# Picking VectorE and ScalarE work by the matmul that needs it, and folding norm sums to 64 partitions

## What was changed

Two things. In `arrange`, every operation gets a `need`: the record number of the earliest matmul that depends on it, directly or through other operations and transfers (beyond the last one if there is none). Among ready operations of VectorE and of ScalarE the model takes the smallest `need`; TensorE, GpSimd and SyncE go by `gidx` as before. In `NormJob`, 30 of the 34 jobs that sum on GpSimd get `fold=True`: ScalarE copies each half of the 128 partitions of the sum over to the other half, GpSimd adds that, so that both halves hold the sum of two partitions, the high part is kept in partitions 0 to 63 and the low part in 64 to 127 of one tile, and one matmul with ones adds all of them. The other four jobs (the third group of either layer's mixer, and the first two of layer 1) stay as they were.

```diff
+        for op in reversed(self.ops):
+            op.need = op.gidx if op.eng == "pe" else min((q.need for q in op.succ), default=len(self.ops))
...
-            pend[op.eng].append((t, op.gidx, op))
+            pend[op.eng].append((t, op.need if op.eng in ('dve', 'act') else op.gidx, op.gidx, op))
...
-            pick = min((x for x in pend[e] if x[0] <= t), key=lambda x: (half and not x[2].half, x[1]))
+            pick = min((x for x in pend[e] if x[0] <= t), key=lambda x: (half and not x[3].half, x[1], x[2]))
...
                 A, B = self.A, self.B
-                copy("pool", nhl[:, 0, A:B], sqx[0][:, A:B], ["sqx0"], ["nh"])
-                tt("pool", nhl[:, 1, A:B], sqx[0][:, A:B], nhl[:, 0, A:B], ALU.subtract, ["sqx0", "nh"], ["nl"])
+                if not self.fold:
+                    copy("pool", nhl[:, 0, A:B], sqx[0][:, A:B], ["sqx0"], ["nh"])
+                    tt("pool", nhl[:, 1, A:B], sqx[0][:, A:B], nhl[:, 0, A:B], ALU.subtract, ["sqx0", "nh"], ["nl"])
+                    return
+                for h in range(2):
+                    act(sqx[1][64 - h * 64:128 - h * 64, A:B], sqx[0][h * 64:64 + h * 64, A:B], ACTF.Copy, ["sqx0"], ["sqx1"])
+                tt("pool", sqx[0][:, A:B], sqx[0][:, A:B], sqx[1][:, A:B], ALU.add, ["sqx0", "sqx1"], ["sqx0"])
+                copy("pool", nhl[:, 1, A:B], sqx[0][:, A:B], ["sqx0"], ["nl"])
+                tt("pool", nhl[:, 0, A:B], sqx[0][:, A:B], nhl[:, 1, A:B], ALU.subtract, ["sqx0", "nl"], ["nh"])
+                act(nhl[0:64, 0, A:B], nhl[0:64, 1, A:B], ACTF.Copy, ["nl"], ["nh"])
...
-                    mm(psb[:, bk, A:B], ones[:, :], nhl[:, 0, A:B], True, False, ["nh", "ones"], pr(bk))
-                    mm(psb[:, bk, A:B], ones[:, :], nhl[:, 1, A:B], False, True, ["nl", "ones"], pr(bk))
+                    mm(psb[:, bk, A:B], ones[:, :], nhl[:, 0, A:B], True, self.fold, ["nh", "ones"], pr(bk))
+                    if not self.fold:
+                        mm(psb[:, bk, A:B], ones[:, :], nhl[:, 1, A:B], False, True, ["nl", "ones"], pr(bk))
```

More of the change, by code:

```diff
@@ L33 @@
                  "waits", "signal", "sig", "K", "epoch", "gidx", "chain", "alias",
-                 "preds", "after", "succ", "left", "cost", "table", "size", "shared", "start", "end", "span", "half", "then")
+                 "preds", "after", "succ", "left", "cost", "table", "size", "shared", "start", "end", "span", "half", "then", "need")
 class _Probe:
@@ L292, in arrange @@
             half = e == "pe" and halves
-            pick = min((x for x in pend[e] if x[0] <= t), key=lambda x: (half and not x[2].half, x[1]))
+            pick = min((x for x in pend[e] if x[0] <= t), key=lambda x: (half and not x[3].half, x[1], x[2]))
             pend[e].remove(pick)
-            op = pick[2]
+            op = pick[3]
             if op.table is not None and op.table != table:
@@ L763, in build_nc, with __init__ @@
         class NormJob:
-            def __init__(self, src, src_res, segs, dst, dres, l, ni, zero=None, lead0=0, keep=None):
+            def __init__(self, src, src_res, segs, dst, dres, l, ni, zero=None, lead0=0, keep=None, fold=True):
                 self.keep = keep
+                self.fold = fold
                 self.src, self.src_res, self.segs, self.dst, self.dres = src, src_res, segs, dst, dres
@@ L1452, in build_nc, with mix_norm @@
         fg = [ffn_groups(l) for l in range(2)]
-        def mix_norm(l, G, keep=None):
+        def mix_norm(l, G, keep=None, fold=True):
             src, sr = (xT, res_none) if l == 0 else (x1, res_of("x1"))
-            return NormJob(src, sr, G.nsegs, G.X[0], G.X[1], l, 0, lead0=G.lead0, keep=keep)
+            return NormJob(src, sr, G.nsegs, G.X[0], G.X[1], l, 0, lead0=G.lead0, keep=keep, fold=fold)
         def fold_pool(l, g):
@@ L1500, in build_nc @@
         G0, G1, G2 = mg[0][0:3]
-        nj2 = mix_norm(0, G2)
+        nj2 = mix_norm(0, G2, fold=False)
         ast["eng"] = "dve"
@@ L1685, in build_nc @@
                 elif l == 0:
-                    first, job = mix_norm(1, mg[1][0]), mix_norm(1, mg[1][1])
+                    first, job = mix_norm(1, mg[1][0], fold=False), mix_norm(1, mg[1][1], fold=False)
                 else:
@@ L1723, in before @@
                         job.scales()
-                ffn_down(l, g, before, mix_norm(1, mg[1][2]) if end else None, begin_1() if end else ())
+                ffn_down(l, g, before, mix_norm(1, mg[1][2], fold=False) if end else None, begin_1() if end else ())
         assert not castq
```

## The program it belongs to

```python
def rms_norm(x, g):
    xf = x.astype(jnp.float32)
    y = xf * lax.rsqrt(jnp.mean(xf * xf, axis=-1, keepdims=True) + EPS)
    return (y * g.astype(jnp.float32)).astype(x.dtype)

def trunk_layer(x, pos, kv_cache, pool_hist, conv_hist, lp):
    xn = rms_norm(x, lp['norm_mix'])
    proj = xn @ lp['w_in']
    q, k, v, pin, gates = jnp.split(proj, cuts, axis=-1)
    ...  # windowed attention a, pooling mixer pl
    ya = a @ lp['w_br_attn']
    yb = pl @ lp['w_br_pool']
    g = jax.nn.sigmoid(gates.reshape(B, T, N_BRANCHES, D_MODEL) + lp['gate_bias'])
    x = x + (g[:, :, 0] * ya + g[:, :, 1] * yb) @ lp['w_out']
    y, conv_state = conv_ffn(rms_norm(x, lp['norm_ffn']), conv_hist, lp['w_up'], lp['conv_w'], lp['conv_b'], lp['w_down'])
    return x + y, ...
```

## Where the time went without the edit

| | before |
|---|---|
| time, median of 3 | 3297.81 us (3297.19 to 3302.41) |
| profiled execution, its own time | 3297.83 us |
| its span, slowest core | 3296.2 us (cores: 3286.7 to 3296.2) |
| PE busy | 3242.6 us, 98% of the span |
| DVE busy | 2133.8 us, 65% |
| ACT busy | 1569.0 us, 48% |
| POOL busy | 1009.3 us, 31% |
| granted TensorE clock, mean | 0.996 |
| chain that ended last | PE 93%, DMA 3%, DVE 2%, issue 1%, ACT 1% |

### Its profile

The page is one execution under the profiler, slowest core; times in us unless marked ns, Lnnn a source line. Parts: engine busy times, 40 slices in busy tenths (PEclk is TensorE's granted clock), DMA queues, the critical chain, the costliest instruction groups (busy, mean ns, idle before and its releaser), DMA issues.

```text
span 3296.2 us, 53679 instructions; the slowest of 8 cores (3286.7 to 3296.2 us)
## 1 busy us (share of the span) xinstructions
PE 3242.6 (98%) x17682; PEld 1597.9 (48%) x17835; DVE 2133.8 (65%) x3379; ACT 1569.0 (48%) x2557; POOL 1009.3 (31%) x1151
## 2 busy tenths in 40 slices
PE   6999999999999999999999999999999999999999
PEld 3544444444444444444444444444455555555554
DVE  4656655657766776677656565665568666686665
ACT  4544444425544554446545444443346544465443
POOL 4232222115432343224342222221233332233211
PEclk9999999999999999999999999999999999999999
DMA  9565554555332334223426222222641122111211
GB/s 199 105 128 116 116 116 103 117 190 172 86 103 83 73 75 111 85 68 68 155 81 158 79 77 77 77 77 105 212 137 49 50 69 69 41 52 47 69 47 46
DMA packets 147617, 320.44 MB, mean 97 GB/s; under 512 B 26352, under 2 KB 85520, under 8 KB 140624
## 3 DMA queue, kind: packets, MB, share of 16 engines
q1 hardware_dynamic: 132896, 211.67, 20.6%
q0 software_dynamic: 6592, 56.79, 11.3%
q10 hardware_dynamic: 7856, 48.53, 4.3%
HBM read 304.18 MB, written 115.41 MB: 127 GB/s over the span
## 4 chain that ended last, share of the span: by engine, by line
PE 93%; DMA 3%; DVE 2%; issue 1%; ACT 1%; SPq 0%; POOL 0%; ACTq 0%; DVEq 0%; POOLq 0%
PE psb L674 91%; PE psb L680 2%; DMA xsl<-xT 1%; DMA sph<-sph 1%; DVE xn L692 1%; DMA xsl<-x 0%; PE psb L1189 0%; DVE tg L692 0%; ACT psb L686 0%; DVE PT L689 0%; SPq L699 0%; DMA atok<-wpt 0%; ACT L686 0%; POOL win L689 0%; DVE xsl L692 0%
## 5 line engine op out<-in xcount | busy, mean ns | idle before, releaser
L674 PE MATMUL psb<-xn,w_up 128*128 128x482 bf16 (+3 forms) x6336 | 1259.2, 362 | 0.0
L674 PEld LDWEIGHTS psb<-xn,w_up 128*128 128x128 bf16 x6336 | 620.0, 98 | 635.9
L689 POOL TENSOR_TENSOR actT<-ug,uv 128x480 bf16<-128x480 f32 (+3 forms) x360 | 424.8, 1180 | 1101.8 <-ACT ug L686 959.9
L692 DVE SCALAR_TENSOR_TENSOR ug<-psb,pv,ug 128x480 f32<-128x480 f32 (+3 forms) x792 | 557.6, 704 | 122.2 <-ACT ug L686 43.5
L674 PE MATMUL psb<-actT,w_dn 128*128 128x480 bf16 (+3 forms) x3168 | 634.5, 361 | 0.1
L692 DVE SCALAR_TENSOR_TENSOR uv<-psb,pv,uv 128x480 f32<-128x480 f32 (+3 forms) x792 | 556.9, 703 | 64.7 <-ACT uv L686 15.0
L686 ACT ACTIVATE ug<-psb,pv 128x480 f32<-128x480 f32 (+3 forms) x396 | 291.0, 735 | 543.3 <-PE psb L674 532.9
L674 PE MATMUL psb<-xn,w_eg 128*128 128x512 bf16 x1985 | 459.9, 379 | 4.2 <-DVE tg L692 2.1
L674 PEld LDWEIGHTS psb<-actT,w_dn 128*128 128x128 bf16 x3168 | 309.3, 98 | 313.6
L686 ACT ACTIVATE uv<-psb,pv 128x480 f32<-128x480 f32 (+3 forms) x396 | 292.1, 738 | 187.0 <-PE psb L674 186.5
L686 ACT ACTIVATE tg<-psb,hgb 128x512 f32<-128x512 f32 (+2 forms) x288 | 185.4, 649 | 326.8 <-PE psb L674 312.3
(11 more groups left out here) (169 smaller groups left out, 2554.3 us busy)
## 6 DMA issues: line engine op xcount, KB each, us to landing
wb<-wun POOLq DMA_DIRECT2D x42, 1024.0 KB, 10.6
xsl<-x SPq DMA_DIRECT2D x68, 512.0 KB, 6.1
xm<-xsl SPq DMA_DIRECT2D x64, 512.0 KB, 5.2
xsl<-xT SPq DMA_DIRECT2D x58, 512.0 KB, 6.4
w_up<-wb ACTq DMA_DIRECT2D x22, 1024.0 KB, 6.5
xsl<-xm SPq DMA_DIRECT2D x28, 482.0 KB, 7.4
xsl<-xm SPq DMA_DIRECT2D x28, 480.0 KB, 5.1
x<-xsl SPq DMA_DIRECT2D x28, 480.0 KB, 3.7
```

The source lines that it names most:

```text
L674: S.op("pe", lambda e: e.matmul(out=out, lhsT=lhsT, rhs=rhs, start=start, stop=stop), reads=reads, writes=writes)
L689: S.op(eng, lambda e: e.tensor_tensor(out=out, in0=a, in1=b, op=op), reads=reads, writes=writes)
L692: S.op("dve", lambda e: e.scalar_tensor_tensor(out=out, in0=a, scalar=s, in1=b, op0=op0, op1=op1), reads=reads, writes=writes)
```

## Timing with the edit

The kernel needs nearly the same time, 0.22% less.

The changed kernel takes 3292.7 us (median of 14 runs), the kernel before, run beside it, 3302.7 us (median of 14). The ratio is 0.9978, 95% interval 0.9970 to 0.9985: 0.22% faster, 3297.8 x 0.0022 = 7.3 us. The medians hold some runs in which one half of the chip ran at a lower granted clock; the ratios leave those out, and the text goes by ratios from here on.

The account below looks back on a forecast made before the run. TensorE was taken to bound the kernel nearly everywhere. From 3297.8 us, 6.4 us for 30 removed matmuls and 2.0 us for the new order came off, giving 3289.4 us; predicted 3289.5 us, range 3282 to 3297 us.

Parts of the forecast that it names:

- TensorE bounds the kernel nearly everywhere: In layer 0's ConvFFN stretch TensorE is busy for all of 650 us, so only less TensorE work shortens it.
- The removed matmuls: One matmul fewer in 30 jobs, 18 of ConvFFN width and 12 of 512 columns: 6.4 us, all on the path.
- The fold's own work is off the path: Three ScalarE copies and one GpSimd addition, about 3.0 us a job, fit within two rounds of mixer matmuls, about 11 us.
- The new order wins 2 us: In layer 1's mixer stretch, a sixth of TensorE's 12.2 us wait, as softmax and gate work comes sooner; ConvFFN nothing.
- The 18.6 us in which TensorE is idle in the first 60 us will mostly stay: At the kernel's start, TensorE's 18.6 us idle go with DMA at 0.98 of its time and mostly remain.
- The rival: ScalarE copies delay evictions, 12 mixer jobs stall TensorE 1.2 us each, order adds 4 us: 3309.8 us; slower, chance 0.09.

## Review

### Why the prediction was right, and where a term was off

The main cause of the measured 7.3 us is the 30 matmuls that the fold removes: about 6.2 us, as priced below. The fold alone took 0.9974 (0.9964 to 0.9985) of the time before; the new order alone 1.0002 (0.9992 to 1.0012); and the full change with its 30 matmuls doubled again 0.9998 (0.9989 to 1.0008). The new order adds close to 2 us inside the mixers, which the slowest core's scatter of several us hides. It shows in the regular mixer groups: the groups of 512 tokens, nearly 80 us each, repeat one pattern, and the time from a matmul of one group to the same matmul five groups on (four in layer 1) repeats to 0.02 us on most cores.

The forecast was 3289.5 us; the measured ratio makes 3290.5 us of the 3297.8 us that it started from. That the change is faster by over 0.2% is not certain: the interval, 0.15% to 0.30%, holds that bound.

- **"TensorE bounds the kernel nearly everywhere": right.** In each ConvFFN stretch (a layer's first to last up-projection matmul) 8 matmuls of the norm went and the stretch became 1.6 us shorter, on every core, 930.4 to 928.8 us and 889.1 to 887.5 us: 0.2 us a matmul, none of it lost.
- **The removed matmuls at 0.20 us (ConvFFN) and 0.23 us (512 columns), 6.4 us in all: right but for the second price.** Over all the runs that the ratios use, the mean core's span is 3291.2 us with the matmuls doubled and 3284.8 us with the change as it is, a difference of 6.4 us (about 0.6 us of standard error). With ten matmuls in place of one, one costs 0.203 and 0.193 us in the ConvFFN stretches and 0.216 us in the regular groups of the mixers. The forecast divided a group's busy time by its count. At 512 columns the count was short of 63 records and so was the busy time, 459.9 us for 1985; the whole group has 472.0 / 2048 = 0.230 us. That still isn't the price: the matmuls of this group (xn, w_eg) come in short runs between others, and the last of each run counts with its whole 0.38 us, though the next matmul starts 0.216 us after it. A long run on core 1 of the changed kernel shows the pace, 64 matmuls in 13.98 us, so (13.98 - 0.38) / 63 = 0.216 us:

```profile
713.29 13.98 PE L676 MATMUL psb<-mixT,w_out 128*128 128x512 bf16 x64
```

  With it the 30 matmuls come to 18 x 0.20 + 12 x 0.216 = 6.2 us. The Trainium skill, TensorE: Matmul & The Clock Gate, Back-to-back issue gap, gives N / 2.4 + 2.5 ns as the gap of a single matmul at the full clock: 203.3 ns at 482 columns, 194.2 ns at 460 and 215.8 ns at 512. By that, the trace agrees. The same section says that this formula is too high for a stream of weight loads and matmuls of 512 columns, which sustains about 131 ns each; here such a stream runs at 216 ns, so the measurement decides against it.
- **The fold's own work is off the path: right.** A job adds three ScalarE copies and one GpSimd addition. The kernel with them and with the matmuls put back takes the time of before. The ConvFFN stretches with them are not 0.1 us longer, and five regular groups of layer 0's mixer take 397.50 us, as they do with the new order and no fold. Only four groups of layer 1's mixer are 0.27 us longer, 318.68 beside 318.41 us.
- **"The new order wins 2 us", as a sixth of the 12.2 us for which TensorE waits in layer 1's mixer stretch: the size came out, the reason didn't.** In the nine regular mixer groups the order alone takes off 398.33 - 397.50 = 0.83 us and 319.52 - 318.41 = 1.11 us, 1.9 us together, and 1.7 us on top of the fold. The mean core's span agrees: 3291.3 us with the order alone beside 3292.8 us before, 1.5 us (about 0.5 us of standard error), and 3291.2 us, about 1.6 us less than before, with the full change and its matmuls doubled. The slowest core alone showed no gain.

  Half of the 12.2 us was no idle time. Core 0 in the kernel before, the part of that stretch past the changeover between the layers (window and its length, then busy us and count of PE, PEld, DVE, ACT and POOL, granted clock, DMA share, GB/s):

```profile
1850.00:2340.00 490.00, 485.61 (x2771) 231.97 (x2827) 289.26 (x466) 221.26 (x322) 123.67 (x152) 1.00 0.26 82
```

  2827 weight loads and 2771 matmuls: 56 records are missing, and with them 4.4 us of busy time. Core 3 of the same execution has them all:

```profile
1720.00:1780.00 60.00, 54.01 (x404) 26.78 (x402) 40.67 (x72) 34.07 (x54) 19.43 (x26) 0.97 0.81 208
1780.00:1850.00 70.00, 69.39 (x562) 34.60 (x561) 40.42 (x84) 28.86 (x52) 15.80 (x20) 1.00 0.35 100
1850.00:2340.00 490.00, 489.96 (x2828) 231.97 (x2825) 289.79 (x466) 220.31 (x320) 121.53 (x149) 1.00 0.25 82
```

  The 6.0 us of real idle time are in 60 us at the changeover, where attention steps of the first group hold TensorE up. There the order won nothing. Waits of TensorE, core 3 before, 1720 to 2340 us (total us, times, longest):

```profile
PE psb L680 <- DVE PT L689: 1.8, 1, 1.8
PE psb L674 <- DVE atok L689: 1.7, 1, 1.7
PE psb L680 <- DVE xsl L689: 0.7, 1, 0.7
```

  and with the new order alone:

```profile
PE psb L682 <- DVE PT L691: 3.2, 2, 2.3
PE psb L676 <- DVE atok L691: 2.1, 2, 1.1
PE psb L682 <- DVE xsl L691: 0.5, 1, 0.5
```

  The waits for the softmax (PT) and its scaled output (atok) are still there, 3.5 us before and 5.3 us with the order, and the stretch of 60 us is no busier (53.26 us on this core):

```profile
1720.00:1780.00 60.00, 53.26 (x388) 26.02 (x388) 40.84 (x72) 32.47 (x53) 19.86 (x26) 0.91 0.76 208
```

  On the cores with whole traces TensorE is idle for 5.9 to 6.6 us between 1700 and 1780 us before, and for 6.6 to 7.0 us with the order alone. That these waits are a chain of dependent steps, which no order of two engines shortens, is argued from the lines and wasn't tried.

  The gain came from where TensorE counts as busy for 489.96 of 490 us. A matmul of 512 columns lasts 0.38 us there and the next can start after 0.216 us, one of 128 columns 0.22 us and the next after 0.056 us, so a wait of about 0.16 us between two of them doesn't show as idle. And the order moved more than the two engines that it names: 357 of VectorE's 3379 places and 238 of ScalarE's 2557 hold another instruction, and so do 510 of TensorE's 17835, because the cost model plays all five engines together. One mixer group of the kernel before, core 1 (start and length of a run in us, its instructions, their count, and in brackets the idle time of the engine ahead of it):

```profile
374.18 0.78 PE L674 MATMUL psb<-w_kv,xn 128*128 128x128 bf16 x11
374.23 0.60 ACT L686 ACTIVATE sq<-psb 128x512 bf16<-128x512 f32 x1 [0.89 <-PE psb L674]
374.94 0.10 PEld L674 LDWEIGHTS psb<-sq,bones_s 128*128 128x128 bf16 x1 [0.15 <-issue]
374.97 0.38 PE L674 MATMUL psb<-sq,bones_s 128*128 128x512 bf16 x1
```

  The matmul that sums the squares (sq, bones_s) stands right behind a run of short matmuls. ScalarE's squares end at 374.83 us, and the matmul's weight load starts 0.11 us later. The matmul starts 227 ns after the one ahead of it, where 56 ns is the pace of those. The same group with the order alone:

```profile
374.53 1.00 PE L676 MATMUL psb<-w_kv,xn 128*128 128x128 bf16 x15
374.90 0.59 ACT L688 ACTIVATE sq<-psb 128x512 bf16<-128x512 f32 x1
375.37 0.81 PE L676 MATMUL psb<-xn,w_eg 128*128 128x512 bf16 x3
375.80 0.10 PEld L676 LDWEIGHTS psb<-sq,bones_s 128*128 128x128 bf16 x1
376.02 0.38 PE L676 MATMUL psb<-sq,bones_s 128*128 128x512 bf16 x1
```

  Three long matmuls now stand between, and the squares are ready. The kernel before has ten such places of 0.17 us, five in each layer (on cores with whole traces), the one with the new order none; nine of them lie in the nine regular groups, 1.5 of the 1.9 us. The other 0.4 us are in two groups of layer 1, where the four q times k matmuls of 64 rows stand together instead of in two pairs. That these waits and pairs are the gain is read from the spacing of the starts; TensorE's order wasn't changed by itself. The forecast had short waits for the softmax and the gates in mind. It didn't have this place, nor that TensorE's own order would move, and a sixth of a wrong 12.2 us came near by luck.

- **"The 18.6 us in which TensorE is idle in the first 60 us will mostly stay": right within the scatter.** The first 60 us keep 15 to 20 us without a busy TensorE (40.4 to 44.7 us busy, over all cores and kernels profiled). Most of the spread between cores arises in the first 100 us: in the changed kernel the core that has started 460 weight loads by then starts its up-projection first, at 723.5 us, the one with 390 last, at 732.0 us, and the others lie between in nearly the same order. From 100 to 720 us TensorE is busy for 618.8 to 619.6 of 620 us on all cores with whole traces. That spread is as large as the whole gain.
- **The rival, 3309.8 us by ScalarE copies that wait behind GpSimd's sums and hold up evictions: did not come about.** It wanted each of 12 mixer jobs to stall TensorE by 1.2 us; five regular mixer groups with the fold and doubled matmuls take the 397.50 us of the order alone, and no ConvFFN stretch grew. In the whole kernel ScalarE sat idle for 1.9 us before its 24 half copies of 512 columns and for 4.7 us before the 16 of 482. These are the groups after the change (count, busy us, mean ns, idle before and what ended it):

```profile
L688 ACT ACTIVATE sqx<-sqx 64x512 f32<-64x512 f32 x24 | 15.1, 628 | 1.9 <-POOL sqx L691 0.9
L688 ACT ACTIVATE sqx<-sqx 64x482 f32<-64x482 f32 x16 | 9.7, 604 | 4.7 <-POOL sqx L691 4.2
```

### What to carry to other kernels

Where one engine is busy for all of a stretch, price a change by what it takes off that engine, and let the other engines carry the replacement: here 0.2 us of TensorE was bought with about 3 us of ScalarE and GpSimd, 30 times over, and nearly all of it came off the time. Take the price from the starts of matmuls in a long run of that shape; busy time over count is too high where a group comes in short runs (0.230 beside 0.216 us here).

Before counting on an engine's idle time, see that it is real: compare the counts of matmuls and weight loads, and read a core whose trace is whole. And where matmuls overlap, a full busy share doesn't mean that nothing waits: here ten waits of 0.17 us stood in a stretch with no idle time, and only the spacing of starts showed them.

To judge a change of 0.2% when the slowest core moves by as much from run to run, use marks inside the program, such as the start of the same matmul in two groups. A scheduler that plays all engines on a cost model also moves the engines that the edit doesn't name, so compare their sequences before giving the cause.

### What was not expected of the hardware

- A copy over 64 partitions costs ScalarE what a pass over 128 does: 628 ns for 64x512 float32, beside 625 ns for the square of 128x512. The fold's two half copies cost twice one full pass.
- One more matmul of the norm costs 0.203 and 0.193 us in the ConvFFN stretches and 0.216 us in the regular mixer groups, in step with its columns. Busy time over count put the last at 0.23 us.
- A stretch that TensorE fills repeats to 0.1 us on all eight cores and in every kernel run (930.4 or 930.5 us with two matmuls a job, 928.8 or 928.9 us with one), and so does a run of regular mixer groups on most cores (396.41 us for five, on all eight cores of the changed kernel), while the time to the first up-projection scatters by 6 to 9 us between the cores of one run.
